# Key transposes placed behind the gate transposes, and the output product split at another point

## The edit

In slots with both a front and a back, other than the first and the one of the sample tile, the key transposes move ahead of the second weighted sums, right behind the gate transposes. Of the three passes of the retention half for output columns 512 to 1023, the first moves ahead of the gate transposes; the second and third stay behind the weighted sums. In the first slot and that of the sample tile the key transposes stay where they were. The instructions and their operands stay the same.

```diff
+            def turn_keys(i, u):
+                t = 2 * i + u
+                wait(pe, kv_done, t + 1)
+                sources = [kv_rows[u]]
...
+                wait(pe, s_masked, 2 * t)
+                wait(pe, ak_lo, t)
+                for s, src in enumerate(sources):
+                    for g in range(2):
+                        last = nc.tensor.transpose(s1_b[:, (2 * s + g) * P:(2 * s + g + 1) * P],
+                                                   src[:, g * P:(g + 1) * P], ident[:, :])
+                last.then_inc(qk_transposed, 1)
...
                     turn_p(*prev, 1)
                     if front:
                         retention_out_0()
+                        retention_out_1(part=(0,))
                     wait(pe, gate_scaled, t)
                     wait(pe, s_masked, 2 * t)
                     for b in range(4):
                         last = nc.tensor.transpose(s0_b[:, b * P:(b + 1) * P], a_gates[1 - u][:, b * P:(b + 1) * P], ident[:, :])
                     last.then_inc(gate_turned, 1)
+                    if front and not pe_turns(i, t):
+                        turn_keys(i, u)
                     weigh(*prev, 1)
                     if front:
-                        retention_out_1(part=(0, 1))
+                        retention_out_1(part=(1,))
...
-                    for s, src in enumerate(sources):
-                        for g in range(2):
-                            last = nc.tensor.transpose(s1_b[:, (2 * s + g) * P:(2 * s + g + 1) * P],
-                                                       src[:, g * P:(g + 1) * P], ident[:, :])
-                    last.then_inc(qk_transposed, 1)
+                    if pe_turns(i, t):
+                        turn_keys(i, u)
                 if back:
                     if front:
                         retention_out_1(part=(2,))
                     wait(pe, ya_lo, t)
```

More of the change, by code:

```diff
@@ L1333, in weigh @@
                 last.then_inc(pv_ready, 1)
+            def turn_keys(i, u):
+                t = 2 * i + u
+                wait(pe, kv_done, t + 1)
+                sources = [kv_rows[u]]
+                if static(i) and t == SAMPLE:
+                    pe.wait_ge(cache_loaded, 6 * 16)
+                    pe.wait_ge(newer_loaded, 3 * 16)
+                    sources.append(kv_cache)
+                wait(pe, s_masked, 2 * t)
[5 more added lines that the diff above has]
+                last.then_inc(qk_transposed, 1)
             def slot_b(i, u):
```

## The computation

```python
h = _rmsnorm(x, norm_g) * (1.0 + scale) + shift
rq, rk, rv, rg, aq, ak, av, ag = _in_proj(h, w_in)      # 1024 -> 3328 columns
...
r_out = _head_norm(r_out).reshape(B, L, RET_WIDTH).astype(x.dtype) * jax.nn.silu(rg)
...
p = jnp.exp(s - m)
denom = jnp.sum(p, axis=-1, keepdims=True) + jnp.exp(sk - m)
return jnp.einsum('...hgqk,...khd->...qhgd', (p / denom).astype(v.dtype), v)
...
a_out = a_out * jax.nn.silu(ag)
y = jnp.concatenate([r_out, a_out], axis=-1) @ w_out
x = x + gate * y
```

## Where the time went without the edit

| what | value |
|---|---|
| median of 3 runs | 2005.58 us |
| the profiled execution, its time being its span | 2005.4 us |
| PE busy | 1951.1 us (97%) |
| DVE busy | 1089.9 us (54%) |
| ACT busy | 635.0 us (32%) |
| POOL busy | 151.4 us (8%) |
| chain that ended last: PE | 93% of the span |
| granted TensorE clock, 1000 to 1900 us | 1.00 of full speed |

### One profiled run, no edit

The page is one execution under the profiler, slowest core; times in us unless marked ns, Lnnn a source line. Parts: engine busy times, 40 slices in busy tenths (PEclk is TensorE's granted clock), DMA queues, the critical chain, the costliest instruction groups (busy, mean ns, idle before and its releaser), DMA issues.

```text
span 2005.4 us, 30575 instructions
## 1 busy us (share of the span) xinstructions
PE 1951.1 (97%) x10240; PEld 1599.2 (80%) x10240; DVE 1089.9 (54%) x2507; ACT 635.0 (32%) x1537; POOL 151.4 (8%) x340
## 2 busy tenths in 40 slices
PE   4999999999999999999899999999999999999997
PEld 2778888888888888887688888788888888888785
DVE  3645555555555555566455555545555554555554
ACT  3311222222222222233334333333433333343332
POOL 0000000000000000000000000000000000000000
PEclk8999999999999999999899999999999999999999
DMA  9654444444444444436434242332424233242431
GB/s 350 203 142 116 117 110 114 107 110 119 119 119 117 104 116 116 106 101 182 126 70 112 61 115 74 99 105 68 115 64 109 82 91 105 68 115 69 104 79 35
DMA packets 460481, 222.22 MB, mean 111 GB/s; under 512 B 405017, under 2 KB 412377, under 8 KB 459425
## 3 DMA queue, kind: packets, MB, share of 16 engines
q1 hardware_dynamic: 460448, 221.81, 40.5%
HBM read 137.33 MB, written 84.42 MB: 111 GB/s over the span
## 4 chain that ended last, share of the span: by engine, by line
PE 93%; issue 2%; DMA 2%; DVE 1%; SPq 1%; ACT 0%; POOL 0%; POOLq 0%; DVEq 0%; ACTq 0%
PE bank L1140 76%; PE bank L1331 3%; PE bank L1314 3%; PE bank L1303 2%; PE bank L1302 2%; PE bank L1272 1%; PE bank L1213 1%; PE bank L1214 1%; PE bank L1218 1%; DMA fin_g<-in_final_g 1%; PE bank L1261 1%; PE bank L1390 1%; DMA xn_scratch<-xn 0%; PE bank L1415 0%; PE bank L1281 0%
## 5 line engine op out<-in xcount | busy, mean ns | idle before, releaser
L1140 PE MATMUL bank<-wh,hh 128*128 128x512 f32 x1584 | 409.2, 401 | 8.0 <-ACT wh L311 4.9
L1140 PE MATMUL bank<-wl,hh 128*128 128x512 f32 x1584 | 399.8, 394 | 0.0
L1140 PE MATMUL bank<-wh,hl 128*128 128x512 f32 x1584 | 399.0, 394 | 0.0
L1140 PEld LDWEIGHTS bank<-wl,hh 128*128 128x128 f32 x1584 | 294.8, 188 | 77.3 <-issue 12.3
L1140 PEld LDWEIGHTS bank<-wh,hl 128*128 128x128 f32 x1584 | 295.8, 188 | 63.3
L1140 PEld LDWEIGHTS bank<-wh,hh 128*128 128x128 f32 x1584 | 291.5, 191 | 67.6 <-ACT wh L311 5.3
L646 ACT ACTIVATE hf<-xn,tiny_a 128x128 f32<-128x128 f32 (+1 forms) x248 | 98.6, 480 | 387.7 <-DVE xn L817 387.7
L709 ACT ACTIVATE s_row<-s_row,tiny_b 128x256 f32<-128x256 f32 x264 | 131.1, 498 | 150.3 <-DVE tiny_b L1001 150.3
L1140 PE MATMUL bank<-wh,yh 128*128 128x512 f32 x528 | 151.4, 408 | 2.2 <-DVE yl L1085 2.2
L1140 PE MATMUL bank<-wh,yl 128*128 128x512 f32 x528 | 146.9, 399 | 0.0
L1140 PE MATMUL bank<-wl,yh 128*128 128x512 f32 x528 | 146.0, 398 | 0.0
(11 more groups left out here) (151 smaller groups left out, 2536.9 us busy)
## 6 DMA issues: line engine op xcount, KB each, us to landing
xt<-in_x_prompt SPq DMA_DIRECT2D x64, 512.0 KB, 4.0
h_scratch<-hf SPq DMA_DIRECT2D x33, 512.0 KB, 2.9
hf<-h_scratch SPq DMA_DIRECT2D x33, 512.0 KB, 4.6
out<-xt SPq DMA_DIRECT2D x32, 512.0 KB, 2.9
xn_scratch<-xn SPq DMA_DIRECT2D x31, 512.0 KB, 2.9
xp<-xn_scratch SPq DMA_DIRECT2D x124, 128.0 KB, 3.7
aq_scratch<-aq_row SPq DMA_DIRECT2D x31, 512.0 KB, 3.6
aq_row<-aq_scratch SPq DMA_DIRECT2D x124, 128.0 KB, 3.7
```

The source lines that it names most:

```text
L1140: ins = mm(out, a[:, k, :], b[:, k, :], start=first and n == part[0] and k == chunks[0], stop=last and n == part[-1] and k == chunks[-1])
```

## Measured

New time over old: 1.0055, so slower.

The changed kernel took 2016.78 us (median of 4 runs, 2015.12 to 2017.80) against 2006.76 us for the kernel before (4 runs): a recorded ratio of 1.0055, with a 95% interval of 1.0039 to 1.0070. The quotient of the two medians, 1.0050, lies inside that interval. The kernel became some 10 us, or 0.5%, slower.

The account below looks back on a forecast made before the run. TensorE was taken to bound the second pass; a 0.28 us gap plus 0.08 us slow start made 0.36 us in each of 31 slots, about 11 us, with no transpose saving, giving 2017 us (2009 to 2022).

Parts of the forecast that it names:

- TensorE bounds the second pass: Second pass: TensorE is busy without a gap, its only wait for yl being the last tile's, 2.2 us.
- the chain from the sums through the gate multiply, the high part and the low part: Behind the weighted sums: it moves with them, ending 2.20 us after the first group starts; work resumes at 2.26 us.
- The gap on TensorE: Before the products needing yl: work resumes after 2.26 us against 1.98 us of cover, a gap of 0.28 us per slot.
- the slow start of the group behind it: First group after the wait: on an empty pipeline it takes 1.03 us instead of 0.95, 0.08 more per slot.
- the key transposes save nothing behind the gate transposes: At their new place the two key transposes, costing 0.20 us between dense groups, still must be streamed; no saving counted.
- VectorE and ScalarE have room later in the slot: In the second pass's slots: both engines keep their order and have room later; no size given.
- the clock stays at its upper level: For the changed kernel: the clock should stay at its upper level; no size given.
- The predicted loss of 11 us: Second pass: 0.36 us in each of 31 slots, about 11 us; slower was given a chance of 0.83.

## Afterwards

### Why the prediction was right

The prediction was 2017 us (2009 to 2022), and 2016.78 us were measured. That the two agree to 0.2 us is partly luck: it was added to 2005.58 us, the median of three runs of the kernel before, whose 25 runs lie between 2002.65 and 2009.30 us.

The main cause of the slowdown is a stop of TensorE in each of 31 slots (turns of the second pass's loop over the tiles). It waits for the low part of the gated attention output (yl), because work that used to stand between the weighted sums and that wait, and so covered the making of yl, was moved ahead of the sums. With the changed order kept and only the wait placed later, so that the two passes of the product which need just the high part no longer wait for yl, the kernel took 2003.95 us against 2006.28 us before (ratio 0.9989, 0.9979 to 0.9998), and the 0.5% were gone.

- That TensorE bounds the second pass and that no other slack takes up a stop was right. A slot grew from 31.81 to 32.17 us, and 31 slots of 0.36 us are 11.2 us; the second pass grew by 11.1 us.
- That the chain from the sums through the gate multiply, the high part and the low part keeps its length and moves along with the sums was right. In the changed kernel, the product that needs yl started 2.25 us after the first group of four matmuls behind the sums (1525.17 to 1527.42); 2.26 us had been put.
- The gap on TensorE and the slow start of the group behind it were put at 0.28 and 0.08 us. The trace has 0.27 and 0.09 us. The Trainium skill (TensorE: Matmul & The Clock Gate, Architectural detail: the array is 16× 32×32, not 1× 128×128) says that the queue can pull weight loads ahead of matmuls in flight. The trace agrees for undisturbed groups, whose load starts 0.23 us ahead of the matmul; behind the wait both start at 1527.42 us.
- That the key transposes save nothing behind the gate transposes was right. Moved alone they left the time at 2006.51 us (ratio 1.0001, 0.9991 to 1.0010), and they take 0.22 us in either place.
- That VectorE and ScalarE have room later in the slot was right as far as the traces show: in the second pass TensorE got no new wait other than that for yl.
- That the clock stays at its upper level was right for the slots: the granted clock was 1.00 in every 100 us from 1000 to 1900 us, before and after.

The costs of the two moves do not add up. The transposes moved alone cost nothing, the first of the three passes (of the retention half of the output product) moved alone made 2010.91 us (ratio 1.0023, 0.14 us a slot), and both together 2016.78 us (0.36 us a slot). In the kernel before, yl was done at 1520.30 us and the products that need it started at 1521.23 us, so some 0.9 us of cover were spare; the pass (0.95 us) uses that up, and from there each move is paid in full: the transposes cost 0.22 us more. With yet another pass moved ahead, 0.93 us more were lost per slot (33.10 against 32.17 us) and the kernel took 2049.27 us.

The predicted loss of 11 us is one above the 10.0 us between the medians. In the profiled pair, the second pass lost 11.1 us up to the last sums, and 1.4 us of that came back in the last tile, where the granted clock differed (see the last section).

### What to carry to other kernels

Before moving work on a saturated engine, find the round trip over the other engines that this work covers (here 2.25 us), and subtract what is left of the cover from the trip's length. Here moving cost nothing until the spare was used up, and beyond it everything, in every turn of the loop. Ask also what each product behind a wait really needs: passes that use only the high part of a split operand can start on that part, and they then cover the making of the low part. Here that took the changed kernel from 2016.78 to 2003.95 us; it was not tried on the kernel before, which had no such stop in its slots. A short stop may be missing from the waits of the matmul row and from its busy share; look at the waits of the weight loads and at the period of the loop.

### What the runs showed that was not expected

In the last tile both kernels stop for the same 2.2 us while TensorE waits for yl. In the profile before, TensorE's mean granted clock was 0.69 of full speed from 1989 to 1991 us and 0.60 from 1990 to 1994 us, a mean between its two levels of 1.2 and 2.4 GHz; the two groups of matmuls behind the stop took 1.87 and 1.51 us, start to start. In the profile after, the clock from 1999 to 2005 us was 1.00, and the same groups took 1.05 and 0.93 us. The third number from the right is the clock, in a stretch of 4 us of the profile before and then of the one after:

```profile
1990.00:1994.00 4.00, 3.95 (x11) 3.16 (x12) 0.00 (x0) 0.00 (x0) 0.00 (x0) 0.60 0.00 0
```

```profile
2001.00:2005.00 4.00, 4.00 (x17) 3.26 (x18) 0.75 (x2) 0.00 (x0) 0.00 (x0) 1.00 0.00 0
```

The slower groups account for 1.4 us of the 1.6 us by which the spans differ less than the second passes. As far as one profile of each kernel shows, the lower clock does not go with the change. In the profiled executions of the four other kernels the same stop was followed by a mean of 0.60 over 4 us with the transposes moved alone (1989 to 1993 us) and with two passes moved (2033 to 2037 us), and by 1.00 with the later wait (1990 to 1994 us) and with one pass moved alone (1996 to 2000 us). Why the same stop meets the lower clock in one execution and not in another is open.
